# A gated hybrid encoder block: the forget gate's softplus by absolute value, and later write-backs of the mixer's weights

## The diff under test

Before, VectorE formed min(-f - b, 30) from the product's PSUM bank, ScalarE took exp and ln(1 + .) of it, and VectorE combined it by max(-f - b, .). Now the bias comes out of the product itself: of the 128 rows of the stationary operand `wfs`, three that held nothing hold the bias split in three bfloat16 parts, and the evacuation of the low-rank activations adds 1 in those rows. ScalarE takes the absolute value straight from the PSUM bank, then exp(-|.|) and ln(1 + .), and VectorE ends with max(bank, 0) + that. `kept_at` moves the write-backs of the mixer's slabs: at the first use now half of the eight projections' slabs and `w_o`; at the second the other four, the pool's gates and `w_up_pool`; at the third the attention's gates and `w_up_xattn`; at the fourth the GLA's gates and `w_up_gla`. Of the FFN's slabs none moves.

```diff
 
         def kept_at(slab):
-            if slab[0] == "up_xattn" or slab[0] == "w_in" and slab[3] >= 4112 + 2048:
-                return 1
-            if slab[0] == "up_gla" or slab[0] == "w_in" and 4112 <= slab[3] < 4112 + 1024:
+            name, _, _, c0, _ = slab
+            if name in ("w1_in", "w2_in"):
+                return 1 if c0 % DFF < (12 if name == "w1_in" else 4) * 128 else 0
+            if name == "up_gla" or name == "w_in" and 4112 <= c0 < 5136:
+                return 3
+            if name == "up_xattn" or name == "w_in" and c0 >= 6160:
                 return 2
-            if slab[0] == "w1_in" and slab[3] % DFF < 12 * 128 or slab[0] == "w2_in" and slab[3] % DFF < 4 * 128:
+            if name == "up_pool" or name == "w_in" and (c0 >= 5136 or c0 in (1536, 512, 2048, 2560)):
                 return 1
...
             for dst, src in ((gng[:], gng_d), (psc[:], psc_d),
                              (invc[:].rearrange("p g t -> p (g t)"), c_invc.partition_broadcast(128)),
-                             (nbf[:], b_f), (w_sel, c_sel)):
+                             (row_one[:], c_one), (w_sel, c_sel)):
                 sp.dma_start(out=dst, in_=src).then_inc(const_in, 16)
             for g in range(8):
-                sp.dma_start(out=w_f32[16 * g:16 * (g + 1), :], in_=w_fu).then_inc(const_in, 16)
+                if g == 3:
+                    for i in range(3):
+                        sp.dma_start(out=w_f32[48 + i:49 + i, :], in_=b_f).then_inc(const_in, 16)
+                    sp.dma_start(out=w_f32[51:64, :], in_=w_fu[0:13, :]).then_inc(const_in, 16)
+                else:
+                    sp.dma_start(out=w_f32[16 * g:16 * (g + 1), :], in_=w_fu).then_inc(const_in, 16)
             keep_weights(4)
...
                 def forget(b):
 
-                    act.wait_ge(dve_done, V["fm", u, b])
-                    act.activation(out=la[:, b, :], in_=la[:, b, :], func=AF.Exp).then_inc(
+                    act.wait_ge(pe_done, P["f", u, b])
+                    act.activation(out=la[:, b, :], in_=bk[(0, 5)[b % 2]][:], func=AF.Abs).then_inc(
+                        act_done, A.tick("af", u, b))
+                    act.wait_ge(act_done, A["af", u, b])
+                    act.activation(out=la[:, b, :], in_=la[:, b, :], func=AF.Exp, scale=-1.0).then_inc(
                         act_done, A.tick("ef", u, b))
...
                     square_out(pv, up, 1, b)
                 act.wait_ge(pe_done, P["flow", u])
-                act.activation(out=flow_s, in_=bk[0][:], func=AF.Copy).then_inc(act_done, A.tick("flow", u))
+                act.activation(out=flow_s, in_=bk[0][:], func=AF.Identity, bias=row_one[:, 0:1]).then_inc(
+                    act_done, A.tick("flow", u))
                 rstd_post(pv, up)
...
             def split_forget():
 
+
                 dve.wait_ge(const_in, consts)
...
                 dve.tensor_copy(out=wflow[:].rearrange("p k (g n) -> p k g n", g=8),
                                 in_=w_low.unsqueeze(2).to_broadcast([128, 8, 8, 16])).then_inc(dve_done, V.tick("wflow"))
+                dve.wait_ge(dve_done, V["wflow"])
+                dve.memset(wflow[:, :, 48:64], 0.0).then_inc(dve_done, V.tick())
                 dve.tensor_scalar(out=w_parts[0], in0=w_f32, scalar1=-1.0, scalar2=None, op0=ALU.mult).then_inc(
...
                         dve.tensor_tensor(out=w_rest, in0=w_rest, in1=w_parts[1], op=ALU.subtract).then_inc(
                             dve_done, V.tick("w rest", 1))
-                dve.tensor_scalar(out=nbf[:], in0=nbf[:], scalar1=-1.0, scalar2=None, op0=ALU.mult).then_inc(
-                    dve_done, V.tick("nbf"))
                 dve.tensor_scalar(out=wfs[:], in0=w_parts[0], scalar1=w_sel[:, 0:1], scalar2=None, op0=ALU.mult).then_inc(
...
                 bk = [psb[(4 + i) % 8] for i in range(8)]
 
-                def forget_in(b):
-                    dve.wait_ge(pe_done, P["f", u, b])
-                    dve.tensor_scalar(out=la[:, b, :], in0=bk[(0, 5)[b % 2]][:], scalar1=nbf[:, b:b + 1],
-                                      scalar2=30.0, op0=ALU.add, op1=ALU.min).then_inc(dve_done, V.tick("fm", u, b))
-
                 def forget_out(b):
 
                     dve.wait_ge(act_done, A["sp", u, b])
-                    dve.scalar_tensor_tensor(out=la[:, b, :], in0=bk[(0, 5)[b % 2]][:], scalar=nbf[:, b:b + 1],
-                                             in1=la[:, b, :], op0=ALU.add, op1=ALU.max).then_inc(dve_done, V.tick("la", u, b))
+                    dve.scalar_tensor_tensor(out=la[:, b, :], in0=bk[(0, 5)[b % 2]][:], scalar=0.0,
+                                             in1=la[:, b, :], op0=ALU.max, op1=ALU.add).then_inc(dve_done, V.tick("la", u, b))
 
...
                 post(pv, up, 2)
                 post(pv, up, 3)
-                forget_in(0)
                 dve.wait_ge(dve_done, V["post", pv, up, 3])
...
                 norm_pre(nx, un, 0)
                 forget_out(0)
-                forget_in(1)
                 norm_pre(nx, un, 1)
                 forget_out(1)
                 norm_pre(nx, un, 2)
-                forget_in(2)
                 norm_pre(nx, un, 3)
                 forget_out(2)
-                forget_in(3)
                 largest(0, 1, 2)
...
         if part is not None:
             sel[g, :, part] = 1.0
-    return ident, invc.reshape(64), sel.reshape(128, 3)
+    sel[3, 0, 0] = sel[3, 1, 1] = sel[3, 2, 2] = 1.0
+    one = np.zeros((128, 1), np.float32)
+    one[48:64] = 1.0
+    return ident, invc.reshape(64), sel.reshape(128, 3), one
 
...
 def make_in_map(inputs, bidx):
     f = lambda a: np.ascontiguousarray(np.asarray(a, dtype=np.float32))
-    ident, invc, sel = _consts()
+    ident, invc, sel, one = _consts()
     m = {
...
         "ffn1_w_in": f(inputs["ffn1_w_in"][0]), "ffn1_w_out": f(inputs["ffn1_w_out"][0]),
         "ffn2_w_in": f(inputs["ffn2_w_in"][0]), "ffn2_w_out": f(inputs["ffn2_w_out"][0]),
-        "w_in": f(inputs["w_in"][0]), "w_fu": f(inputs["w_fu"][0]), "b_f": f(np.asarray(inputs["b_f"][0]).reshape(4, 128).T),
+        "w_in": f(inputs["w_in"][0]), "w_fu": f(inputs["w_fu"][0]), "b_f": f(inputs["b_f"][0]).reshape(1, 512),
         "w_pool": f(inputs["w_pool"][0]), "w_mem_kv": f(inputs["w_mem_kv"][0]),
...
         "gng": f(np.asarray(inputs["gla_norm_g"][0]).reshape(8, 128).T),
         "psc": f(np.asarray(inputs["pool_scale"][0]).reshape(4, 128).T),
-        "c_ident": ident, "c_invc": invc, "c_sel": sel,
+        "c_ident": ident, "c_invc": invc, "c_sel": sel, "c_one": one,
     }
```

More of the change, by code:

```diff
@@ L110, in emit @@
     w_fu = din("w_fu", [16, 512])
-    b_f = din("b_f", [128, 4])
+    b_f = din("b_f", [1, 512])
     w_pool = din("w_pool", [4, 128, 128])
@@ L124, in emit @@
     c_sel = din("c_sel", [128, 3])
+    c_one = din("c_one", [128, 1])
     y = nc.dram_tensor("y", [S_LEN, D], F32, kind="ExternalOutput").ap()
@@ L156, in emit @@
         wfs = sb("wfs", [128, 512], BF16)
-        nbf = sb("nbf", [128, 4], F32)
+        row_one = sb("row_one", [128, 1], F32)
         KT = sb("KT", [128, 4, MEM], BF16)
@@ L260, in emit @@
         w_low = xres[:, 11, 776:840].bitcast(BF16).rearrange("p (k n) -> p k n", k=8)
-        consts = 16 * 13
+        consts = 16 * 16
         def slot_fill(i):
```

## What the kernel has to compute

```python
def token_mixing(h, mem, w_in, w_fu, b_f, ...):
    q, k, v, g_out, f_low, p_in, xq, gates = jnp.split(h @ w_in, idx, axis=-1)
    f = (f_low @ w_fu + b_f).astype(jnp.float32)               # rank 16 to 512 channels
    log_a = (jax.nn.log_sigmoid(f) / 16.0).reshape(B, S, 4, 128)
    o = gla_chunked(q, k, v, log_a)                            # decayed state per 64 frames
    y_a = (rms_norm(o) * jax.nn.silu(g_out)) @ w_up_gla
    y_b = multiscale_pool(p_in, ...) @ w_up_pool
    y_c = memory_cross_attention(xq, ...) @ w_up_xattn
    gt = jax.nn.sigmoid(gates)
    return (gt[0] * y_a + gt[1] * y_b + gt[2] * y_c) @ w_o

def reference(x, mem, ...):
    x = x + 0.5 * rms_norm(swiglu(rms_norm(x), ffn1_w_in, ffn1_w_out))
    x = x + rms_norm(token_mixing(rms_norm(x), mem, ...))
    x = x + 0.5 * rms_norm(swiglu(rms_norm(x), ffn2_w_in, ffn2_w_out))
    return rms_norm(x)
```

## Baseline

| | |
|---|---|
| time before, median of 3 | 3293.65 us (3289.9 the lowest) |
| profiled execution: time, span of its slowest core | 3293.82 us, 3292.3 us |
| TensorE matmuls busy (PE) | 3149.9 us, 96% of the span |
| VectorE busy (DVE) | 1386.8 us, 42% |
| ScalarE busy (ACT) | 1213.9 us, 37% |
| GpSimd busy (POOL) | 238.2 us, 7% |
| device memory read, written | 465.74 MB, 72.35 MB |
| chain that ended last | PE 76%, DMA 6%, DVE 6%, ACT 5%, issue 5% |

### Its profile

One profiled execution on the slowest core, in us unless ns is written; L12 is line 12 of the kernel. 1 busy time (PEld: TensorE's weight loads), 2 busy tenths in 40 slices (PEclk: granted clock), 3 DMA queues, 4 the chain that ended last, 5 costly groups with the idle time before them and its releaser, 6 DMA issues.

```text
span 3292.3 us, 46391 instructions; the slowest of 8 cores (3259.3 to 3292.3 us)
## 1 busy us (share of the span) xinstructions
PE 3149.9 (96%) x15744; PEld 1460.6 (44%) x15744; DVE 1386.8 (42%) x2042; ACT 1213.9 (37%) x2403; POOL 238.2 (7%) x384
## 2 busy tenths in 40 slices
PE   6999899999999999999999999999999998989998
PEld 2444444444444444444444444444444444444443
DVE  2216647421421575741242266664133227575313
ACT  4115536322411463631241245553133126363313
POOL 1101000000000000000000000000000000000000
PEclk9999999999999999999999999999999999999999
DMA  8899985977873646262353353434155153434323
GB/s 167 155 211 185 186 191 110 170 178 130 213 217 103 183 116 188 97 179 83 112 185 126 127 161 120 150 110 140 64 167 173 61 170 116 157 113 154 97 80 138
DMA packets 208693, 475.92 MB, mean 145 GB/s; under 512 B 61648, under 2 KB 151888, under 8 KB 174672
## 3 DMA queue, kind: packets, MB, share of 16 engines
q0 software_dynamic: 127168, 354.61, 42.4%
q1 hardware_dynamic: 30608, 105.76, 9.6%
q10 hardware_dynamic: 50688, 12.59, 2.3%
HBM read 465.74 MB, written 72.35 MB: 163 GB/s over the span
## 4 chain that ended last, share of the span: by engine, by line
PE 76%; DMA 6%; DVE 6%; ACT 5%; issue 5%; ACTq 0%; DVEq 0%; SPq 0%; POOL 0%; POOLq 0%
PE ps L446 76%; DMA wring<-w_up_gla 2%; DVE ybuf L1542 2%; DMA wring<-ffn_w_out 2%; ACT state L1274 2%; DMA wring<-ffn_w_in 1%; ACT state L992 1%; DVE nmax L1516 1%; DVE uT L1564 1%; DVE hbuf L1347 1%; DMA xres<-x 1%; DMA y<-xres 1%; DVE state L1641 1%; ACT hbuf L1316 1%; DVE uT L1504 1%
## 5 line engine op out<-in xcount | busy, mean ns | idle before, releaser
L446 PE MATMUL ps<-hT,wring 128*128 128x512 bf16 x8704 | 1952.7, 381 | 29.9 <-ACT uT L1151 12.0
L446 PEld LDWEIGHTS ps<-hT,wring 128*128 128x128 bf16 x8704 | 846.3, 98 | 1057.3 <-issue 74.9
L446 PE MATMUL ps<-wring,uT 128*128 128x512 bf16 x3328 | 722.7, 379 | 2.4 <-DMA wring<-ffn_w_out 2.3
L1440 DVE TENSOR_TENSOR uT<-satmp,ps 128x512 bf16<-128x512 f32 x352 | 241.4, 687 | 913.7 <-PE ps L446 872.4
L1031 ACT ACTIVATE satmp<-ps 128x512 f32<-128x512 f32 x352 | 209.9, 598 | 874.7 <-PE ps L446 874.5
L446 PEld LDWEIGHTS ps<-wring,uT 128*128 128x128 bf16 x3328 | 325.0, 98 | 393.9 <-issue 4.0
L430 POOL DMA_DIRECT2D wring<-wscr x294 | 163.5, 556 | 2305.8 <-PE ps L446 2130.8
L1358 DVE TENSOR_TENSOR ybuf<-ps,gbuf 128x512 f32<-128x512 f32 x192 | 132.4, 691 | 398.2 <-ACT state L985 395.0
L985 ACT ACTIVATE state<-ps 128x512 bf16<-128x512 f32 x192 | 114.9, 598 | 469.2 <-PE ps L446 458.0
L446 PE MATMUL ps<-uT,wring 128*128 128x512 bf16 x1024 | 257.1, 384 | 16.5 <-DMA wring<-w_up_gla 13.9
L1303 ACT ACTIVATE satmp<-ps 128x512 f32<-128x512 f32 x192 | 114.0, 598 | 392.6 <-DVE uT L1674 134.3
(11 more groups left out here) (118 smaller groups left out, 1597.6 us busy)
## 6 DMA issues: line engine op xcount, KB each, us to landing
wring<-wscr POOLq DMA_DIRECT2D x220, 1024.0 KB, 6.1
wscr<-wring SPq DMA_DIRECT2D x44, 1024.0 KB, 10.0
wring<-ffn_w_in POOLq DMA_DIRECT2D x24, 1024.0 KB, 17.5
wring<-wscr POOLq DMA_DIRECT2D x46, 512.0 KB, 5.4
wring<-wscr POOLq DMA_DIRECT2D x28, 768.0 KB, 5.5
wring<-w_in POOLq DMA_DIRECT2D x20, 1024.0 KB, 23.1
xres<-x SPq DMA_DIRECT2D x32, 512.0 KB, 7.9
y<-xres SPq DMA_DIRECT2D x32, 512.0 KB, 5.9
```

Of the source, the lines that this page charges most:

```text
L446: return pe.matmul(out, lhsT=lhsT, rhs=rhs, start=start, stop=stop)
L1440: dve.tensor_tensor(out=uT[:, j, h * U:(h + 1) * U], in0=satmp[:, i % 2, :], in1=psb[(base + 2 * (i % 3) + 1) % 8][:], op=ALU.mult).then_i ...
```

## Forecast, written ahead of the run

The prediction took TensorE, busy 96% of the span, to bound the kernel. From 3293.65 us, -6 for the forget gate and +2 for the write-backs gave about 3289.5 us, range 3280 to 3299.

## Measured

The edit hardly moved the run time (-0.2%).

The changed kernel takes 0.998 of the time of the kernel before, 95% interval 0.9971 to 0.999. That is 6.6 us less (3.3 to 9.6), or 3287 us beside 3293.65; 3289.5 was predicted, in a range of 3280 to 3299. In the profiled execution cores 0 to 3 ran at a lower granted clock than the others, so the rows after are those of core 4 (span 3291.0 us, clock 0.990).

What follows compares the result with a forecast made beforehand.

Steps and rivals of the forecast that it cites:

- -6 for the forget gate: Steady mixer halves: L1504 leaves VectorE, ScalarE moves forward about 1 us, TensorE gains 1 us in each of six halves.
- +2 for the write-backs: TensorE's waits for float32 mixer slabs: about -6 us in the first half, +4, +1, +3 in the next three.
- First half, forecast -6: Fewer stores should bring the first half's 9.9 us of slab waits near the second's 3.7, about -6 us.
- Second half +4, third +1, fourth +3: Four groups of slabs are read in float32 once more, adding 4, 1 and 3 us of wait in these halves.
- In the first tile: First two halves: ScalarE also evacuates the turned activations, which fills its gaps, so no forget gate gain.
- No table load: Slower case: each of 32 abs passes costs two table loads, 82 us of ScalarE, about 3350 us; over 2% slower 0.03.

## Afterwards

### Why the prediction was right about the time and wrong about its parts

The time came out 6.6 us shorter (3.3 to 9.6), and 4 was forecast. The forecast was -6 for the forget gate and +2 for the write-backs. The parts run alone point the other way: the write-backs alone measured -6.9 us (ratio 0.9979, interval 0.9967 to 0.999), the forget gate alone -2 us with an interval across none (0.9994, 0.9981 to 1.0008, so -6 lies just inside its end). **The main cause of the gain is that eight of 14 slabs are no longer written back while the first mixer half streams its weights: that half alone became 9.1 us shorter.** Two errors of opposite sign made the sum come out near; that it did was luck.

- **First half, forecast -6.** It was taken to fall from 9.9 us of wait, read on the core that waited longest (11.4 there with 1.5 for a `w_in` slab that was left out; the mean of the cores is 6.5), to the 3.7 us that the second half then had. But the second half had 3 MB of stores of its own, so 3.7 was no floor. With four of the eight projections, the pool's gates and `w_up_pool` no longer written back during the first half, its waits went to 0 on every core. Its float32 loads are the same before and after, only stores left it, and the half became 9.1 us shorter: the 6.5 us of mean wait, and with it a lower granted clock (0.97 to 0.99 on the cores before, 0.99 to 1.00 with the later write-backs alone, over the 200 us that hold this half).
- **Second half +4, third +1, fourth +3.** The second and fourth came out near: the stretches that begin with them grew by 4.6 and 2.6 us. The third became 2.0 us shorter. The step that failed was to price a float32 read and leave out the store: in the third half the attention's 3 MB are stored now, where 4 MB of GLA slabs were.
- **What a store costs was shown by putting all of them into the first half:** the least data read of all (454.21 MB beside 465.74), waits of 23.2 us there, and 18 us slower. The change reads 14.7 MB more and is faster. Here stores beside float32 loads are dearer than the loads that are saved: the half's first slab of `w_up_gla`, asked for at the same moment in each, lands after 10.1 us with the later write-backs, 12.4 before and 21.5 with all stores there. Whether the number of stores or their place counts more, no run separates: the six that are left in the first half are its first four slabs and `w_o`, none beside the gates.
- **The forget gate, forecast -6.** The mechanism was right as far as it went: VectorE's first pass stood behind 1.28 us norms, and without it the scores' exponentials start 0.77 us sooner. The position was the cost: with the same pass kept, but queued one norm earlier, the kernel measured 0.9982 (0.9966 to 0.9998). TensorE's 1.18 us wait for the pool's first evacuation, from which the gain was read, came 0.6 to 1.0 us earlier but kept its length (1.2 us on the mean with either gate); what went is another wait of 1.2 us, ahead of the projections' products, for an evacuation that stood on ScalarE behind head 2's exp (1.21 us a half before, 0.06 with the changed gate alone). What failed is the step from "ScalarE moves forward" to "TensorE gains 1 us in each of six halves". Three of the six gained 0.5 to 0.9 us. In the other three (the first halves of tiles 2 to 4) the issue of the fourth transposing DMA then held ScalarE's queue for 4 to 8 us in 23 of 24 cases (median 1.5 before), and TensorE's read of the memory came 1 us later, not 1 us earlier. With one 512 KB gain load of SyncE, until then some 4 us ahead of that issue, sent out 23 us later, all these issues fell below 2 us, the read came 0.6 to 1.2 us earlier than before, and the forget gate alone measured 0.998 (0.9968 to 0.9991), near the -6 that had been forecast. The intervals with and without the hold overlap; the traces decide.
- **In the first tile** no gain was looked for. With the forget gate alone, the scores' probabilities are turned 0.5 us later in the first half and 1.1 later in the second. There ScalarE also evacuates the turned activations, and its extra 2.4 us of abs per half may not find room; no run tests that.
- **No table load** came with abs: 67 before and 67 after.

Open: why the issue is held. That the gain load causes it is shown; which part of the path fills up is not. Its distance alone does not decide: with VectorE's queue reordered the fourth issue came 3.9 us after the same load (median) and was held for over 4 us in 5 of 24 cases, with the changed gate 4.2 us after it and in 23 of 24, before 4.9 us after it and in 2 of 24. A transpose stood 0.3 us ahead of the gain load in the kernel before, 0.7 with the changed gate and 2.2 with the new order, and none of these distances orders the outcomes either.

### What to carry to other kernels

A wait read in one stretch already holds that stretch's own stores and loads; before it is used as the price of another stretch, list what both of them move, writes too. When a change moves an engine's queue by a microsecond, look for what the other queues send out at that moment: an issue of a DMA is an instruction of its engine, and one badly timed bulk load cost the changed gate 1.7 to 2.1 us in each of three halves. Where a pass seems to cost, first try it one place earlier in its queue; here that alone measured 0.9982, and removing it 0.9994, or 0.998 with the bulk load held back.

### What the runs showed of the hardware

- An issue of a transposing DMA, usually 1.25 us, stopped ScalarE's instructions for up to 8 us when a 512 KB broadcast load from another engine's queue had gone out about 4 us ahead; with that load 23 us later, none of 48 took over 2 us. The Trainium skill, "DMA: Bandwidth & Descriptors", section "Issuing engines are not separate DMA queues", says that DMAs started by the scalar, sync or gpsimd engine run on the same 16 DMA engines and interleave. A load of one queue that delays the other's work fits that; that the issue itself is held is shown by the traces alone.
- The more slabs a half wrote back to device memory, the longer a float32 load of one slab took from issue to landing: the half's first slab of `w_up_gla` 10.1, 12.4 and 21.5 us on the mean with 6, 14 and 22 slabs written back in the same half.
- Neighbouring cores (0 and 1, 2 and 3, and so on) are not alike: in all eight profiles one of each pair is 10 to 28 us longer (3292.2 and 3266.7, 3259.9 and 3287.6 before; 3255.9 and 3283.4 with the queue reordered), and which one changes from run to run. A trace of one core is to be compared with one that lies on the same side of its pair, or as a mean over all cores, as above.
- ScalarE's evacuation of the low-rank activations went from 0.598 to 0.687 us when it changed from a copy without a bias to an identity with a column of a tile as bias.
